# A decoder layer on 8 cores: a fourth bank for the attention's scores, and the later norms' weights and biases turned into rows by TensorE

## The chip, the cores and the metric

The kernel runs on all 8 NeuronCores of one Trainium2 chip, each with its own program copy and its own inputs; no core talks to another. Each core has TensorE (PE, which multiplies matrices into 8 banks of PSUM), VectorE (DVE), ScalarE (ACT), GpSimd (POOL) and SyncE (SP), here the queue that issues every DMA. The metric is the device time of the slowest core, in microseconds (us).

## What is computed

One layer: a SwiGLU half-step, a gated merge of two sparse attentions, and a second SwiGLU half-step, each modulated by the condition `c` and followed by a layer norm. 512 tokens of width 1024. Cut to what matters here:

```python
x = layer_norm(ALPHA * x + 0.5 * g1 * swiglu(modulate(x, sh1, sc1), ffn1_w_in, ffn1_w_out), ln1_g, ln1_b)
h = modulate(x, sh2, sc2) @ w_mix_in              # queries, keys, values, gates
ya, yb = dsa_mixer(...), nsa_mixer(...)           # softmax(q @ k.T * scale) @ v, masked
merged = sigmoid(gm_a) * (ya @ w_br_a) + sigmoid(gm_b) * (yb @ w_br_b)
x = layer_norm(ALPHA * x + g2 * (merged @ w_mix_out), ln2_g, ln2_b)
f2 = swiglu(modulate(x, sh3, sc3), ffn2_w_in, ffn2_w_out)
x = layer_norm(ALPHA * x + 0.5 * g3 * f2, ln3_g, ln3_b)
```

## The kernel before

Every core computes the first half-step and the keys for all 512 tokens (its own 64 tokens stand last), and from the queries on only its own 64. The weights come as a **stream** of 192 units of 512 KB (128 x 1024 f32), issued in one fixed order by SP (L406) into a ring of SBUF buffers `raw...`. A unit is issued as soon as the unit that held its buffer before has been used. New buffers join the ring as other tiles die: `inputs`, `sources`, `tmp` (after the attention) and `merged` (one buffer, once the gated branches are read).

The order on each engine is written out by hand. From about 480 us on it is:

- **Attention** (`scores`, `turns`, `values` on PE; `maxima`, `factors` on DVE; `exps`, `turned_copy` on ACT). There are 12 items in 6 pairs. PE writes the scores of item i into `bank[i % 3]`, DVE takes their maximum, ACT their exponential, DVE scales, PE turns four 128x128 blocks, ACT copies them out, PE multiplies by the values. `scores(p)` waits for `exp_done >= 2p - 1` (L735 and on), since its second bank was read by item 2p - 2.
- **Branches and merge**: units `br` (L546), then `by_rows` (L814) turns the residual `res` and the gate column of `mod` into rows: for each block of 128 columns one matmul with the identity, 8 in all, whose left side is a column repeated 64 times. ACT copies each result into SBUF (`rest`, `gate_rows`). `gate_b` is the sigmoid of `bank[7]`, taken by ACT behind the attention (L1042). Then the units `mo` into `bank[1]`.
- **Norm 2** (`own_norm(0)`): DVE makes z (L1467, L1468), ACT squares it (L1118), PE adds up (L837), DVE makes `zn` (L1484), PE turns it (L557), DVE and ACT make `us`, the input of the second half-step.
- **Second half-step**: 22 pairs of units `hid2` in 6 strips, then 11 pairs `out2` into `bank[1]`. `own_pair` (L546) uses two units at once, 4 matmuls a pair (8 in the last, narrow strip). The trace records each f32 matmul twice, so a pair is x8.
- **Norm 3** (`own_norm(1)`) on DVE, ACT and PE, and the store.

The rest of norm 2 (`rest`, L1492 and L1493) and norm 3 (L1471, L1501, L1505) need ln2_g, ln2_b, ln3_g and ln3_b as rows of 512, the same on 64 partitions. They are the tile `rows`, 128 x 4 x 512 f32, loaded by two DMAs (L399) of one DRAM row of 8 KB each, repeated over 64 partitions. SP issues them once `m_gated` and the last branch unit are through, ahead of the unit in `raw_merged`. The same numbers also lie in `vec`, loaded at the start, as columns (index `V_LN`).

Of the kernel before, what the change touches and what calls it, by code (L numbers as in the profile page):

```python
# [29 lines left out]
P = 128  # L30
# [134 lines left out]

def decoder_layer(nc, x_t, c_row, w_ada_t, vecs, consts, rope_tab, small_w, ln_rows, stream, out):
    ctx = ExitStack()
    with ctx:
# [38 lines left out]
        def at(name, kb, shape, dt=F32):  # L207
# [52 lines left out]
        rest = at("rest", 62, [P, W])  # L260
        rows = at("rows", 88, [P, 4, W])
        gate_rows = at("gate_rows", 100, [P, 2, W])
# [55 lines left out]
        y_ready = sem("y_ready")  # L318
        gates_ready = sem("gates_ready")

        m_gated, m_turned, m_ready = (sem(n) for n in ("m_gated", "m_turned", "m_ready"))
        rows_loaded, rest_made, rest_ready, gate_row_made, gate_row_ready = (
            sem(n) for n in ("rows_loaded", "rest_made", "rest_ready", "gate_row_made", "gate_row_ready"))
        z_ready, zsq_ready, own_stats, own_var, own_std, own_normed = (
# [181 lines left out]
        def _(pe):  # L506
# [212 lines left out]
            def scores(p):  # L719

                kind, half = PAIRS[p]
                m = int(kind != "a")
                keys = {"s": roped[0], "w": roped[1], "a": k_a}[kind]
                if p == 0:
                    pe.wait_ge(v_read, 2)
                    pe.wait_ge(q_roped, 2)
                else:
                    pe.wait_ge(exp_done, 2 * p - 1)
                if p == 1:
                    pe.wait_ge(kv_up_read, 1)  # L730
                if half == 0:
                    pe.wait_ge(key_roped, {"s": 1, "w": 3, "a": 4}[kind])
                if p == 4:
                    pe.wait_ge(q_roped, 3)
                    pe.wait_ge(mask_ready, 1)  # L735
                for g in range(2):
                    for n in range(2):
                        mm(bank[(2 * p + g) % 3][rows_of(n), :], q_f[m][rows_of(g), 2 * half + n, :], keys[rows_of(g), :],  # L738
                           start=True, stop=False)
                for g in range(2):  # L740
                    ps = bank[(2 * p + g) % 3]
# [90 lines left out]
            gate_row(1, 8)  # L832

            def own_norm_stats(p):
# [15 lines left out]

            for s, (_, w) in enumerate(STRIPS2):
                if s >= 2:
                    pe.wait_ge(h_read, s - 1)
                for i in range(DC * w // UW):
                    if s == 0:
                        pe.wait_ge((u3_front, u3_back)[i % 2], i // 2 + 1)
                    own_pair(U[("hid2", s, i, 0)], U[("hid2", s, i, 1)], H_BANK[s % 2], us3, i, DC, w)
                    if s and i == 0:
                        turn_hidden(s - 1)
            for i in range(FC * W // UW):  # L860
                if i == 1:
# [6 lines left out]
        def _(act):  # L868
# [170 lines left out]

            def gate_sigmoid(m):  # L1040
                act.wait_ge(units_done, U[("gm", m, 3, 1)] + 1)
                nc.scalar.activation(gates[m][:, :], bank[7][:, :], ACT.Sigmoid).then_inc(gates_ready, 1)  # L1042

            gate_sigmoid(1)
            act.wait_ge(strip_turned, 2)
# [26 lines left out]


            act.wait_ge(cs_max, 1)
            nc.scalar.activation(cmp_p[:, :, :], cmp_s[:, :, :], ACT.Exp).then_inc(cs_exp, 1)

            def exps(i):
                act.wait_ge(max_done, i + 1)
                if i >= PROBS:
                    act.wait_ge(t_done, i - PROBS + 1)  # L1080
                nc.scalar.activation(probs[i % PROBS][:, :], bank[i % 3][:, :], ACT.Exp, bias=nmax[:, i % 4:i % 4 + 1],
                                     accum_out=sums[:, i:i + 1]).then_inc(exp_done, 1)
# [22 lines left out]
            y_move(0)  # L1105
            gate_sigmoid(0)

# [24 lines left out]
            copy(gate_rows[:, 1, :], bank[3][:, :]).then_inc(gate_row_ready, 1)  # L1132


            def gated(s):
# [6 lines left out]
            for s, (_, w) in enumerate(STRIPS2):  # L1142
                if s:
                    gated(s - 1)
                act.wait_ge(units_done, U[("hid2", s, DC * w // UW - 1, 1)] + 1)
                if s >= 2:
# [7 lines left out]
        def _(dve):  # L1154
# [274 lines left out]
            def maxima(i):  # L1429
                dve.wait_ge(s_done, i + 1)  # L1430
                if i >= 4:
                    dve.wait_ge(exp_done, i - 3)
                nc.vector.tensor_reduce(nmax[:, i % 4:i % 4 + 1], bank[i % 3][:, :], AX, ALU.max, negate=True).then_inc(max_done, 1)

# [28 lines left out]
            def own_norm(p, last_unit):  # L1463
# [5 lines left out]
                if p:  # L1469
                    dve.wait_ge(z_ready, 2)  # L1470
                    mark(tt(zg[:, :], z[:, :], rows[:, 2, :], ALU.mult))  # L1471
                dve.wait_ge(own_stats, p + 1)
# [18 lines left out]
            dve.wait_ge(rows_loaded, 32)  # L1491
            step(stt(out=rest[:, :], in0=zn[:, :], scalar=ALPHA, in1=rows[:, 0, :], op0=ALU.mult, op1=ALU.mult))  # L1492
            mark(stt(out=rest[:, :], in0=rows[:, 1, :], scalar=ALPHA, in1=rest[:, :], op0=ALU.mult, op1=ALU.add))  # L1493

# [5 lines left out]
            own_norm(1, UNITS - 1)  # L1500
            mark(stt(out=zg[:, :], in0=rows[:, 2, :], scalar=st[:, 2:3], in1=zg[:, :], op0=ALU.mult, op1=ALU.add))  # L1501
            by_std(1)
            for n in range(2):
                half = slice(n * W // 2, (n + 1) * W // 2)
                stt(out=zsq[:, half], in0=zg[:, half], scalar=st[:, 6:7], in1=rows[:, 3, half], op0=ALU.mult, op1=ALU.add)\  # L1505
                    .then_inc(final_ready, 1)


def _layout(inputs, np):
# [28 lines left out]
    in2, out2 = f["ffn2_w_in"][0], strips(f["ffn2_w_out"][0], W)  # L1538
    ln_rows = np.stack([f[k][0].reshape(2, W) for k in ("ln2_g", "ln2_b", "ln3_g", "ln3_b")], 1)
    cols = {n: strips(x, width)[0] for n, x, width in (("qi", qi, NI * HD), ("qb", qb, W), ("qa", qa, W))}  # L1540
# [42 lines left out]
    def pe(v):  # L1583
# [10 lines left out]
        "small_w": c(small_w),  # L1594
        "ln_rows": c(ln_rows),
        "stream": stream,
# [47 lines left out]
```

## Time and profile before

| | us |
|---|---|
| median of 3 runs | 623.89 |
| lowest and highest | 622.03, 624.31 |
| the profiled execution's own time | 621.58 |
| its span on the slowest core (core 0) | 619.7 |
| PE busy, of the span of core 0 | 571.3 (92%) |
| DVE / ACT / POOL busy | 337.1 / 204.2 / 42.8 |
| DMA moved | 143.67 MB |

The span runs from the first to the last instruction of a core. Busy shares are averages over stages with different limits: the chain of waits and the windows tell what a stage waits for. The printed end of a matmul is modelled, so neighbours overlap.

### The profile page before, as it was taken

What the parts mean: (1) busy time and instruction counts of PE and PEld (TensorE: products, weight loads), DVE (VectorE), ACT (ScalarE), POOL (GpSimd) and SP (SyncE); (2) the same over time, 40 slices, a digit from 0 to 9 for tenths busy, and PEclk for the clock granted to TensorE, in tenths of its full rate; (3) what the DMA queues carried; (4) which work ended last, traced back from release to release, by engine and by line L of the source; (5) the groups of instructions that cost most, each with busy time, mean ns of one, the idle gap of its engine ahead of it and who ended that gap; (6) DMA issues with size and microseconds to landing.
All of it is one profiled execution on the core that took longest, in us unless ns stands there. A gap on an engine that the chain in (4) does not pass through costs nothing.

```text
span 619.7 us, 6914 instructions; the slowest of 8 cores (612.9 to 619.7 us)
## 1 busy us (share of the span) xinstructions
PE 571.3 (92%) x2667; PEld 400.7 (65%) x2667; DVE 337.1 (54%) x526; ACT 204.2 (33%) x314; POOL 42.8 (7%) x46
## 2 busy tenths in 40 slices
PE   2998999999999999999999999299989989799995
PEld 0876788888888888888888787186545445333421
DVE  2767555656565556656556477855689382310002
ACT  3344553211232322122232335476224465321200
POOL 0000000000000000000000000843720000000000
PEclk9999999999999999999999999689979999989998
DMA  7999944754665666566476222336849999999992
GB/s 198 345 291 328 330 158 170 260 179 173 237 238 183 246 231 204 189 238 237 159 250 236 102 103 102 136 89 222 315 133 284 336 344 319 330 297 331 345 313 92
DMA packets 40228, 143.67 MB, mean 232 GB/s; under 512 B 4610, under 2 KB 4866, under 8 KB 40068
## 3 DMA queue, kind: packets, MB, share of 16 engines
q1 hardware_dynamic: 40196, 143.23, 68.5%
q8 instruction: 21, 0.34, 0.2%
q14 instruction: 11, 0.09, 0.1%
HBM read 142.95 MB, written 0.26 MB: 231 GB/s over the span
## 4 chain that ended last, share of the span: by engine, by line
PE 79%; DVE 4%; DMA 3%; ACT 3%; issue 2%; DVEq 0%; SPq 0%; ACTq 0%
PE bank L523 18%; PE bank L525 18%; PE bank L524 18%; PE bank L546 14%; DMA raw<-stream 3%; PE bank L689 1%; PE bank L759 1%; PE bank L777 1%; PE bank L738 1%; PE bank L617 1%; DVE xa L1321 1%; PE bank L618 1%; PE bank L557 1%; PE bank L619 1%; ACT w_hi L879 1%
## 5 line engine op out<-in xcount | busy, mean ns | idle before, releaser
L1174 DVE TENSOR_TENSOR w_lo<-raw,w_hi 128x1024 fp32r<-128x1024 f32 x71 | 86.8, 1225 | 122.2 <-ACT w_hi L879 122.2
L879 ACT ACTIVATE w_hi<-raw 128x1024 fp32r<-128x1024 f32 x75 | 79.1, 1057 | 186.7 <-PE bank L525 173.4
L523 PE MATMUL bank<-u_hi,w_hi 128*128 128x512 f32 x336 | 131.4, 391 | 0.7 <-ACT tmp L935 0.7
L524 PE MATMUL bank<-u_lo,w_hi 128*128 128x512 f32 x336 | 130.8, 389 | 0.0
L525 PE MATMUL bank<-u_hi,w_lo 128*128 128x512 f32 x336 | 130.7, 389 | 0.0
L1197 DVE SCALAR_TENSOR_TENSOR ada<-ada,c_act 128x1024 f32<-128x1024 f32 x72 | 86.3, 1218 | 7.1 <-ACT c_act L926 6.9
L523 PEld LDWEIGHTS bank<-u_hi,w_hi 128*128 128x128 f32 x336 | 63.0, 188 | 17.8 <-issue 3.6
L525 PEld LDWEIGHTS bank<-u_hi,w_lo 128*128 128x128 f32 x336 | 63.1, 188 | 13.2
L524 PEld LDWEIGHTS bank<-u_lo,w_hi 128*128 128x128 f32 x336 | 63.1, 188 | 12.9
L523 PE MATMUL bank<-h_hi,w_hi 128*128 128x512 f32 x176 | 69.1, 393 | 1.2 <-DVE h_lo L1254 1.1
L525 PE MATMUL bank<-h_hi,w_lo 128*128 128x512 f32 x176 | 68.5, 389 | 0.0
L524 PE MATMUL bank<-h_lo,w_hi 128*128 128x512 f32 x176 | 68.5, 389 | 0.0
L523 PEld LDWEIGHTS bank<-h_hi,w_hi 128*128 128x128 f32 x176 | 33.0, 188 | 10.0 <-DVE h_lo L1254 2.4
L525 PEld LDWEIGHTS bank<-h_hi,w_lo 128*128 128x128 f32 x176 | 33.0, 188 | 7.0
L524 PEld LDWEIGHTS bank<-h_lo,w_hi 128*128 128x128 f32 x176 | 33.0, 188 | 6.8
L454 POOL TENSOR_TENSOR xa<-xa,tmp 128x512 f32<-128x512 f32 x8 | 11.4, 1459 | 317.0 <-ACT tmp L879 317.0
L546 PE MATMUL bank<-raw,us 128*64 128x512 f32 (+1 forms) x124 | 33.1, 584 | 0.0
L573 PE MATMUL bank<-u_hi,w_hi 128*128 128x512 f32 x64 | 18.3, 432 | 12.1 <-ACT w_hi L879 12.1
L879 ACT ACTIVATE h_hi<-tmp 128x512 fp32r<-128x512 f32 x22 | 13.9, 633 | 37.6 <-DVE tmp L1250 37.6
L577 PE MATMUL bank<-u_lo,w_hi 128*128 128x512 f32 x64 | 25.4, 397 | 0.0
L578 PE MATMUL bank<-u_hi,w_lo 128*128 128x512 f32 x64 | 25.3, 395 | 0.0
L573 PEld LDWEIGHTS bank<-u_hi,w_hi 128*128 128x128 f32 x64 | 12.6, 205 | 18.3 <-ACT w_hi L879 15.8
(261 smaller groups left out, 625.2 us busy)
## 6 DMA issues: line engine op xcount, KB each, us to landing
raw<-stream SPq DMA_DIRECT2D x127, 512.0 KB, 8.2
ada<-w_ada_t SPq DMA_DIRECT2D x72, 512.0 KB, 5.6
raw_inputs<-stream SPq DMA_DIRECT2D x20, 512.0 KB, 17.4
raw_xa<-stream SPq DMA_DIRECT2D x16, 512.0 KB, 13.4
raw_hidden<-stream SPq DMA_DIRECT2D x12, 512.0 KB, 13.1
raw_sources<-stream SPq DMA_DIRECT2D x8, 512.0 KB, 17.6
raw_tmp<-stream SPq DMA_DIRECT2D x8, 512.0 KB, 14.4
xa<-x_t SPq DMA_DIRECT2D x8, 256.0 KB, 9.4
```

The source lines that it names most:

```text
L454: tt(xa[:, k, :], xa[:, k, :], tmp[2][:, :], ALU.subtract).then_inc(centred, 1)
L523: mm(psum[:, :], hi[:, w], x_hi[:, k, :], start=k == 0, stop=False)
L524: mm(psum[:, :], hi[:, w], x_lo[:, k, :], start=False, stop=False)
L525: last = mm(psum[:, :], lo[:, w], x_hi[:, k, :], start=False, stop=k == count - 1)
L546: last = mm(psum[rows_of(half), :w], x[:, k, :], raw[SLOT[u]][:, j * w:(j + 1) * w], start=k == 0, stop=k == chunks - 1)
L557: last = nc.tensor.transpose(to[:, c * P:(c + 1) * P], src[:, c * P:(c + 1) * P], ident)
L573: mm(bank[j][:, :], hi[:, cols[j]], u_hi[:, k, :], start=k == 0, stop=False)
L577: mm(bank[j][:, :], hi[:, cols[j]], u_lo[:, k, :], start=False, stop=False)
L578: last = mm(bank[j][:, :], lo[:, cols[j]], u_hi[:, k, :], start=False, stop=k == DC - 1)
L879: return nc.scalar.activation(to, of, ACT.Copy, scale=scale)
L1174: tt(lo[:, :], raw[SLOT[u]][:, :], hi[:, :].bitcast(F32), ALU.subtract).then_inc(lo_ready, 1)
L1197: nc.vector.scalar_tensor_tensor(out=w, in0=w, scalar=1.0, in1=c_act[:, :], op0=ALU.mult, op1=ALU.mult, accum_out=mod[:, a:a + 1]).then_in ...
```

## The change

**Four score banks.** The scores of item i go into `S_BANK[i % 4]`, the banks 0, 1, 2 and 7. `scores(p)` now waits for `exp_done >= 2p - 2`, and for p = 1 for `gate_read` instead: bank 7 held the sum for `gate_b`. ACT therefore copies that sum into `gates[0]` ahead of the attention, and takes the sigmoid in place behind it, where it took it before.

**Rows by PE.** The two DMAs `rows`, their DRAM tensor and `rows_loaded` go. PE makes each of the four rows with `by_rows` from a column of `vec` (`norm_row`): row 0 behind the second gate row, rows 1 and 2 behind the statistics of norm 2, row 3 ahead of strip 1 of the second half-step. ACT copies each out of its bank (7, 2, 1, 3) into `norm_rows`, which lies where `rows` lay. PE waits for `rows_ready` before it writes the banks of rows 1 and 2 again.

```diff
+        S_BANK = [bank[0], bank[1], bank[2], bank[7]]
...
-                    for s in range(2):
-                        sp.dma_start(rows[rows_of(s), :, :], ln_rows[s].partition_broadcast(T)).then_inc(rows_loaded, 16)
...
+                elif p == 1:
+                    pe.wait_ge(kv_up_read, 1)
+                    pe.wait_ge(gate_read, 1)
                 else:
-                    pe.wait_ge(exp_done, 2 * p - 1)
-                if p == 1:
-                    pe.wait_ge(kv_up_read, 1)
+                    pe.wait_ge(exp_done, 2 * p - 2)
...
+            def norm_row(n):
+                if n == 2:
+                    pe.wait_ge(z_ready, 1)
+                if n == 3:
+                    pe.wait_ge(gate_row_ready, 2)
+                by_rows(ROW_BANK[n], lambda k: vec[:, V_LN + (2 + n) * DC + k:V_LN + (2 + n) * DC + k + 1].to_broadcast([P, T])).then_inc(row_made, 1)
+
+            norm_row(0)
...
             own_norm_stats(0)
+            norm_row(1)
+            norm_row(2)
...
+                if s == 1:
+                    pe.wait_ge(rows_ready, 2)
+                    norm_row(3)
...
+            act.wait_ge(units_done, U[("gm", 0, 3, 1)] + 1)
+            copy(gates[0][:, :], bank[7][:, :]).then_inc(gate_read, 1)
             act.wait_ge(cs_max, 1)
             nc.scalar.activation(cmp_p[:, :, :], cmp_s[:, :, :], ACT.Exp).then_inc(cs_exp, 1)
...
+            def row_copy(n):
+                act.wait_ge(row_made, n + 1)
+                copy(norm_rows[:, n, :], (bank[7], bank[2], bank[1], bank[3])[n][:, :]).then_inc(rows_ready, 1)
```

SP's queue around the two DMAs, where the kernel waits for the gated branches; before:

```order
91-239 L406 DMA raw_54<-stream 128x1024
92-240 L406 DMA raw_55<-stream 128x1024
93-241 L406 DMA raw_inputs_68<-stream 128x1024
94:242 L399 DMA rows<-ln_rows 64x2048 x2
95-243 L406 DMA raw_merged_86<-stream 128x1024
96-244 L406 DMA raw_inputs_69<-stream 128x1024
97-245 L406 DMA raw_inputs_70<-stream 128x1024
```

and now:

```order
92-240 L405 DMA raw_55<-stream 128x1024
93-241 L405 DMA raw_inputs_68<-stream 128x1024
94:242 L405 DMA raw_merged_86<-stream 128x1024
95-243 L405 DMA raw_inputs_69<-stream 128x1024
96-244 L405 DMA raw_inputs_70<-stream 128x1024
```

The units keep their order; two transfers between them are gone, and `rows_loaded` with them.

PE in norm 2, between the last unit of `mo` and the first of the second half-step (`us_151` is its input, L557 and L556 the turning of `zn`); before:

```order
191-1889 L546 MATMUL bank<-raw_inputs_76,ms 64x512
192:1890 L814 MATMUL bank<-con,mod 64x128 x8
193-1891 L837 MATMUL bank<-st,con 128x2
194-1892 L557 MATMUL bank<-con,zn 128x128 x4
195-1893 L546 MATMUL bank<-raw_inputs_77,us_151 64x512
```

and now:

```order
1889 L545 MATMUL bank<-raw_inputs_76,ms 64x512
1890 L814 MATMUL bank<-con,mod 64x128 x8
1891 L814 MATMUL bank<-con,vec 64x128 x8
1892 L848 MATMUL bank<-st,con 128x2
1893 L814 MATMUL bank<-con,vec 64x128 x16
1894 L556 MATMUL bank<-con,zn 128x128 x4
1895 L545 MATMUL bank<-raw_inputs_77,us_151 64x512
```

8 matmuls came in ahead of the statistics and 16 behind them, in front of the turning of `zn`. The other 8 stand 16 stream matmuls further on.

ACT just ahead of the attention; now:

```order
208 L896 ACTIVATE kcmp<-bank 128x64
209 L896 ACTIVATE v_cmp<-bank 32x64 x4
210 L896 ACTIVATE gate_b<-bank 128x512
211 L1091 ACT_TABLE_LOAD
212 L1091 ACTIVATE cmp_p<-cmp_s 128x128
213 L1097 ACTIVATE tmp_93,sums<-bank,nmax 128x512
```

The row of `gate_b` is new there; the rest is as before, and the table load for the exponential now stands behind it.

## Rows read from the trace of the kernel before

**Rows 1.** Spans and mean granted clock of three cores.
```profile
core 0: 619.7 us, clock 0.976
core 4: 617.2 us, clock 0.978
core 7: 619.1 us, clock 0.984
```

**Rows 2.** Page, 40 equal slices of core 0: DMA busy tenths.
```profile
DMA  7999944754665666566476222336849999999992
```

**Rows 3.** Chain of waits from 590 us, core 0: start, length, what.
```profile
591.64 18.49 DMA raw<-stream
...
610.17 1.95 PE bank L546 x6
```

**Rows 4.** Windows of core 0: stretch, busy by engine, PEclk, DMA share, GB/s.
```profile
484.00:541.00 57.00, 49.19 (x409) 25.60 (x405) 22.66 (x65) 26.90 (x63) 0.00 (x0) 1.00 1.00 333
541.00:555.00 14.00, 13.50 (x58) 4.72 (x60) 1.90 (x6) 4.25 (x9) 0.00 (x0) 0.88 1.01 272
555.00:604.00 49.00, 47.77 (x230) 16.75 (x226) 2.91 (x7) 6.07 (x12) 0.00 (x0) 1.00 1.00 334
```

**Rows 5.** The same window on core 4.
```profile
541.00:555.00 14.00, 13.53 (x58) 4.75 (x60) 2.91 (x7) 4.25 (x9) 0.00 (x0) 0.88 1.00 315
```

**Rows 6.** The same window on core 7.
```profile
541.00:555.00 14.00, 14.00 (x62) 4.59 (x60) 0.88 (x2) 3.12 (x6) 0.00 (x0) 0.89 1.01 240
```

**Rows 7.** Instructions of tile `rows`, core 0: durations in ns, first and last start.
```profile
L399 SPq DMA_DIRECT2D rows<-ln_rows x2: 664/924/1183, 528.7 to 529.5; - x2
...
DMA to landing us min/median/max: 19.8/22.3/24.7
```

**Rows 8.** Who waited for whom from 470 us, SP's queue: total, times, longest.
```profile
SPq L406 <- PE bank L546: 41.4, 26, 8.3
```

**Rows 9.** Chain of waits of the whole span: a strip of `hid2`, and two pairs of `out2`.
```profile
560.85 7.02 PE bank L546 x32
...
587.64 3.63 PE bank L546 x16
```

**Rows 10.** Line L546 from 590 us: what ended PE's idle time, us and times.
```profile
  DMA raw<-stream: 5.4, 6
  DMA raw_tmp<-stream: 2.0, 3
```

**Rows 11.** Timeline of the attention's start: start, length, instruction, [idle before, releaser].
```profile
490.94 1.94 PE L546 MATMUL bank<-raw,us 128*64 128x512 f32 x8
...
492.00 1.28 ACT L1075 ACT_TABLE_LOAD   x1
...
494.35 0.31 ACT L1075 ACTIVATE cmp_p<-cmp_s 128x128 f32<-128x128 f32 x1 [1.06 <-DVE cmp_s L1418]
...
496.05 1.09 PE L738 MATMUL bank<-roped,q_f 64*64 64x512 f32 x8 [1.38 <-ACT tmp L1081]
...
499.48 0.63 PE L759 MATMUL bank<-con,tmp 128*128 128x128 f32 x4 [1.70 <-ACT cmp_t L879]
...
503.46 1.09 PE L738 MATMUL bank<-roped,q_f 64*64 64x512 f32 x8 [0.92 <-ACT tmp L1081]
```

**Rows 12.** Timeline of norm 2, same columns.
```profile
536.26 1.04 PE L814 MATMUL bank<-con,mod 128*64 128x128 f32 x16
...
538.88 0.35 PE L837 MATMUL bank<-st,con 128*128 128x2 f32 x2 [1.58 <-ACT zsq L1118]
...
541.03 0.66 PE L557 MATMUL bank<-con,zn 128*128 128x128 f32 x4 [1.80 <-DVE zn L1484]
...
544.44 0.58 ACT L879 ACTIVATE gate_rows<-bank 128x512 f32<-128x512 f32 x1
```

**Rows 13.** Windows of core 0, columns as in Rows 4.
```profile
539.10:542.50 3.40, 1.13 (x8) 0.66 (x9) 2.23 (x9) 1.07 (x4) 0.00 (x0) 1.00 1.01 311
542.50:545.90 3.40, 3.40 (x10) 0.98 (x8) 0.11 (x1) 2.49 (x5) 0.00 (x0) 0.50 1.09 281
```

More of the change, by code:

```diff
@@ L163, with decoder_layer @@
 ARENA = 191
-def decoder_layer(nc, x_t, c_row, w_ada_t, vecs, consts, rope_tab, small_w, ln_rows, stream, out):
+def decoder_layer(nc, x_t, c_row, w_ada_t, vecs, consts, rope_tab, small_w, stream, out):
     ctx = ExitStack()
@@ L260, in decoder_layer @@
         rest = at("rest", 62, [P, W])
-        rows = at("rows", 88, [P, 4, W])
+        norm_rows = at("norm_rows", 88, [P, 4, W])
         gate_rows = at("gate_rows", 100, [P, 2, W])
@@ L318, in decoder_layer @@
         y_ready = sem("y_ready")
-        gates_ready = sem("gates_ready")
+        gate_read, gates_ready = sem("gate_read"), sem("gates_ready")
         m_gated, m_turned, m_ready = (sem(n) for n in ("m_gated", "m_turned", "m_ready"))
-        rows_loaded, rest_made, rest_ready, gate_row_made, gate_row_ready = (
-            sem(n) for n in ("rows_loaded", "rest_made", "rest_ready", "gate_row_made", "gate_row_ready"))
+        row_made, rows_ready, rest_made, rest_ready, gate_row_made, gate_row_ready = (
+            sem(n) for n in ("row_made", "rows_ready", "rest_made", "rest_ready", "gate_row_made", "gate_row_ready"))
         z_ready, zsq_ready, own_stats, own_var, own_std, own_normed = (
@@ L737, in scores @@
                     for n in range(2):
-                        mm(bank[(2 * p + g) % 3][rows_of(n), :], q_f[m][rows_of(g), 2 * half + n, :], keys[rows_of(g), :],
+                        mm(S_BANK[(2 * p + g) % 4][rows_of(n), :], q_f[m][rows_of(g), 2 * half + n, :], keys[rows_of(g), :],
                            start=True, stop=False)
                 for g in range(2):
-                    ps = bank[(2 * p + g) % 3]
+                    ps = S_BANK[(2 * p + g) % 4]
                     if kind == "a":
@@ L832, in _ @@
             gate_row(1, 8)
+            ROW_BANK = (bank[7], bank[2], bank[1], bank[3])
+            def norm_row(n):
[5 more added lines that the diff above has]
+            norm_row(0)
             def own_norm_stats(p):
@@ L859, in _ @@
                         turn_hidden(s - 1)
+            pe.wait_ge(rows_ready, 3)
             for i in range(FC * W // UW):
@@ L1038, in _ @@
                 nc.scalar.activation(gate_sw[rows, :, :], gates_of[rows, 1:, :, o], ACT.Sigmoid).then_inc(small_read, 1)
[L1040 to L1044, printed above, removed]
+            act.wait_ge(units_done, U[("gm", 1, 3, 1)] + 1)
+            nc.scalar.activation(gates[1][:, :], bank[7][:, :], ACT.Sigmoid).then_inc(gates_ready, 1)
             act.wait_ge(strip_turned, 2)
@@ L1080, in exps @@
                     act.wait_ge(t_done, i - PROBS + 1)
-                nc.scalar.activation(probs[i % PROBS][:, :], bank[i % 3][:, :], ACT.Exp, bias=nmax[:, i % 4:i % 4 + 1],
+                nc.scalar.activation(probs[i % PROBS][:, :], S_BANK[i % 4][:, :], ACT.Exp, bias=nmax[:, i % 4:i % 4 + 1],
                                      accum_out=sums[:, i:i + 1]).then_inc(exp_done, 1)
@@ L1105, in _ @@
             y_move(0)
-            gate_sigmoid(0)
+            act.wait_ge(gate_read, 1)
+            nc.scalar.activation(gates[0][:, :], gates[0][:, :], ACT.Sigmoid).then_inc(gates_ready, 1)
             act.wait_ge(rest_made, 1)
@@ L1132, in _ @@
             copy(gate_rows[:, 1, :], bank[3][:, :]).then_inc(gate_row_ready, 1)
+            def row_copy(n):
+                act.wait_ge(row_made, n + 1)
+                copy(norm_rows[:, n, :], (bank[7], bank[2], bank[1], bank[3])[n][:, :]).then_inc(rows_ready, 1)
+            for n in range(3):
+                row_copy(n)
             def gated(s):
@@ L1144, in _ @@
                     gated(s - 1)
+                if s == 1:
+                    row_copy(3)
                 act.wait_ge(units_done, U[("hid2", s, DC * w // UW - 1, 1)] + 1)
@@ L1432, in maxima @@
                     dve.wait_ge(exp_done, i - 3)
[L1433 removed]
+                nc.vector.tensor_reduce(nmax[:, i % 4:i % 4 + 1], S_BANK[i % 4][:, :], AX, ALU.max, negate=True).then_inc(max_done, 1)
             def factors(i):
@@ L1470, in own_norm @@
                     dve.wait_ge(z_ready, 2)
-                    mark(tt(zg[:, :], z[:, :], rows[:, 2, :], ALU.mult))
+                    dve.wait_ge(rows_ready, 4)
+                    mark(tt(zg[:, :], z[:, :], norm_rows[:, 2, :], ALU.mult))
                 dve.wait_ge(own_stats, p + 1)
@@ L1490, in _ @@
                     u3.then_inc(u3_front, 1)
-            dve.wait_ge(rows_loaded, 32)
-            step(stt(out=rest[:, :], in0=zn[:, :], scalar=ALPHA, in1=rows[:, 0, :], op0=ALU.mult, op1=ALU.mult))
-            mark(stt(out=rest[:, :], in0=rows[:, 1, :], scalar=ALPHA, in1=rest[:, :], op0=ALU.mult, op1=ALU.add))
+            dve.wait_ge(rows_ready, 2)
+            step(stt(out=rest[:, :], in0=zn[:, :], scalar=ALPHA, in1=norm_rows[:, 0, :], op0=ALU.mult, op1=ALU.mult))
+            mark(stt(out=rest[:, :], in0=norm_rows[:, 1, :], scalar=ALPHA, in1=rest[:, :], op0=ALU.mult, op1=ALU.add))
             for s, (_, w) in enumerate(STRIPS2):
@@ L1500, in _ @@
             own_norm(1, UNITS - 1)
-            mark(stt(out=zg[:, :], in0=rows[:, 2, :], scalar=st[:, 2:3], in1=zg[:, :], op0=ALU.mult, op1=ALU.add))
+            mark(stt(out=zg[:, :], in0=norm_rows[:, 2, :], scalar=st[:, 2:3], in1=zg[:, :], op0=ALU.mult, op1=ALU.add))
             by_std(1)
@@ L1504, in _ @@
                 half = slice(n * W // 2, (n + 1) * W // 2)
-                stt(out=zsq[:, half], in0=zg[:, half], scalar=st[:, 6:7], in1=rows[:, 3, half], op0=ALU.mult, op1=ALU.add)\
+                stt(out=zsq[:, half], in0=zg[:, half], scalar=st[:, 6:7], in1=norm_rows[:, 3, half], op0=ALU.mult, op1=ALU.add)\
                     .then_inc(final_ready, 1)
@@ L1538, in _layout @@
     in2, out2 = f["ffn2_w_in"][0], strips(f["ffn2_w_out"][0], W)
-    ln_rows = np.stack([f[k][0].reshape(2, W) for k in ("ln2_g", "ln2_b", "ln3_g", "ln3_b")], 1)
     cols = {n: strips(x, width)[0] for n, x, width in (("qi", qi, NI * HD), ("qb", qb, W), ("qa", qa, W))}
@@ L1635 @@
     nc = bacc.Bacc("TRN2", target_bir_lowering=False)
-    names = ("x_t", "c_row", "w_ada_t", "vecs", "consts", "rope_tab", "small_w", "ln_rows", "stream")
+    names = ("x_t", "c_row", "w_ada_t", "vecs", "consts", "rope_tab", "small_w", "stream")
     args = [nc.dram_tensor(k, maps[0][k].shape, mybir.dt.from_np(maps[0][k].dtype), kind="ExternalInput").ap() for k in names]
```

1 line of the change is left out of this document (removed).

## The prediction

> **What bounds the kernel now.** I read the spans of all cores first: they differ by some us and all show nearly the full clock, so core 0, the slowest, can stand for the rest [rows 1]. Next the chain of waits, from its end. The last matmuls of L546 end at 610.17 + 1.95 = 612.1 [rows 3]; the 7.6 us from there to the end of the span, norm 3 and the store, are left alone by the change. Ahead of it stands one DMA, a unit of the stream, issued at 591.64 and 18.49 us on its way [rows 3]. A unit of 524 KB is 1.57 us of traffic at the 333.5 GB/s of the windows on both sides [rows 4], so 18.49 us are a backlog of about 12 units: the queue is full, and the last unit lands when everything ahead of it has. The slices of the page say since when: the DMA engines are at 9 tenths or more from about 480 us to 605 [rows 2]. From there on the end of the kernel is the start of that stretch, plus its bytes over its rate, plus the last matmuls (1.95 us) and the 7.6 us. PE, at 92% the busiest engine of the page, is not the bound in this stretch: L546 waits 5.4 + 2.0 us for units from 590 us on [rows 10].
>
> **What the two row transfers cost the queue.** They are issued at 528.7 and 529.5 and land 19.8 and 24.7 us later [rows 7], so they move at about 541 to 555 us. The windows show 333 GB/s before that stretch, 334 after it, and 272 in it, with the DMA engines as busy (1.01) as on both sides [rows 4]. Two terms:
> - their own bytes: 2 x 64 x 8 KB = 1.05 MB, at 333.5 GB/s 3.14 us;
> - the lower rate while they move: 14.0 x (1 - 272 / 333.5) = 2.58 us.
>
> Together 5.7 us on core 0. On core 7 the window shows 240 GB/s [rows 6]: 14.0 x (1 - 240 / 333.5) + 3.14 = 7.1 us. On core 4 it shows 315 [rows 5]: 0.8 + 3.14 = 3.9 us. That the low rate belongs to these transfers is my reading of where it lies (after an equal load on both sides, on every core looked at); nothing else in the queue changes there.
>
> **Part 1: the transfers go.** All units behind them land earlier by their price, as the queue stays full: the last unit was issued 18.49 us before it landed, and with 5.7 us less there still are 12.8 us, 8 units, ahead of it. SP does wait for buffers that PE frees (41.4 us in 26 waits, [rows 8]), but into a full queue. So the last unit lands 5.7 us earlier on core 0, and its last matmul ends at 612.1 - 5.7 = 606.4.
>
> **Is PE ready by then?** A strip of 4 pairs takes 7.02 us without waits [rows 9], 1.755 a pair. At 587.64 PE begins the second and third of the 11 pairs of `out2`, behind the last turning of a strip, and at 591.3 it has them done [rows 9]; the other 8 take 14.0 us, so PE alone would end at 605.3 (the waits of [rows 10], 7.4 us, give 604.7). What the change adds to PE or takes from it moves this number, and counts only beyond 606.4:
> - Row 0 (8 matmuls, 16 recorded, 1.04 us as the gate row, [rows 12]) lies between that gate row and the statistics. The gate row starts at 536.26 and the statistics at 538.88 after 1.58 us of idle time: cover enough, nothing.
> - Rows 1 and 2, an estimated 1.8 us (each is printed as 1.04, and printed ends overlap the next start, so 0.9 each from start to start), lie in the 1.80 us before the turning of `zn` [rows 12]: a fit with nothing to spare, 0 to 0.3 us; I take 0.1.
> - Row 3, ahead of strip 1, has no cover: 0.9 us.
> - ACT's copies, 4 x 0.58 us [rows 12], start at 544.44 behind the inputs of the half-step and would end at 546.8 with the gate row's; the next thing ACT does is to copy strip 0, which cannot end before 541.7 + 7.0 = 548.7. PE wants the rows' banks again only in strip 1. So the copies and the wait for `rows_ready` are hidden. DVE's `rest` no longer waits for a DMA; nobody waited for it.
>
> **Part 2: four score banks.** The trace shows the wait that goes twice: 1.38 us at 496.05 and 0.92 us at 503.46 [rows 11]. Behind the first PE next stands 1.70 us at 499.48 for the copy of `cmp_t` by ACT, which hangs on the chain of DVE and ACT and not on the scores; so the 1.38 us turn into a longer wait there, worth 0. Behind the second PE is busy, so 0.9 us stay. The bounds are 0 and 2.3. Against it stands the new copy on ACT, 0.6 us ahead of the exponential's table load. That load ran at 492.00 in ACT's idle time; now it stands behind the copy, which waits for the last gate unit (490.94 + 1.94 = 492.9, [rows 11]), and 0.6 + 1.28 us from there end at 494.8 where `cmp_p` began at 494.35: up to 0.5 us later, of which DVE's first maximum covers most; 0.1 us. `scores(1)` waits for the copy, which is done at 493.5; PE is then still at `scores(0)`, which itself starts after 492.9 and takes 1.09. Net for PE: -0.8 us. But all this lies inside the stretch in which the DMA queue is full, and moves no unit: the units that PE needs next landed long ago, and the ones that end the kernel come by their bytes. Its worth now is 0, as long as the queue ends last.
>
> **Sum.** PE alone: 605.3 + 0.1 + 0.9 - 0.8 = 605.5. The queue: 606.4. The queue still ends last, by 0.9 us. Spans: core 0 619.7 - 5.7 = 614.0, core 4 617.2 - 3.9 = 613.3, core 7 619.1 - 7.1 = 612.0. The slowest stays core 0, 5.7 us shorter, so the profiled execution's 621.58 would be 615.9. The median of the runs was 2.3 us above that execution, so 623.89 - 5.7 = **618.2 us**. Bounds of this case: 3.9 (core 4's price) to 7.1 (core 7's), so 616.8 to 620.0. Chance 0.55.
>
> **Rivals.**
> *The transfers cost only their bytes.* The low rate might be contention from the other cores at that time, who would still stream. Then only 3.1 us go: 620.8. For it: with 8 cores at one stage, all slow down together. Against it: the rate falls just where the rows move, with an equal load around it. The bytes' time is within 0.5% by a hair. Chance 0.13, half of it on either side of that line. The Trainium skill says, on the page "HBM Reference", section "Specifications (TRN2)", that the two cores of a domain share its bandwidth and that each gets about 358 GB/s when both stream. By that rule every byte has one price, and 1.05 MB would be 2.9 us; the 333 GB/s around the stretch agree with it as a ceiling, the 272 and 240 in it speak against it as a price.
>
> *PE takes over.* The second window of norm 2 is at clock 0.50 (1.2 GHz) after a stretch in which PE was busy 1.13 of 3.40 us [rows 13]. If rows 1 and 2 ran at that clock, 1.8 us would be 3.5, of which 1.7 stick out in front of `zn`; with row 3, and nothing won in the attention, PE ends at 605.3 + 1.7 + 0.9 = 607.9, 4.2 us before now: 619.7. Chance 0.12.
>
> *More than the sum.* The new matmuls fill just the idle stretch behind which the clock fell. If it stays at 2.4 GHz there, PE gets back 1.7 us (half of the 3.4) and would end at 603.8; if the queue gives up core 7's 7.1 us and more on every core, the end is 603.8, 8.3 us earlier: 615.6. Chance 0.12.
>
> *It doesn't do what it says.* The time of the transfers goes, but units are then issued late, since PE frees their buffers no earlier (the 26 waits), and the queue runs empty in between. The full queue at 591.64 speaks against it. Within 0.5%, about 623. Chance 0.04.
>
> *Slower.* The mechanism is PE's clock in the second half-step. Each further stretch of 3.4 us at 0.50 costs PE 1.7 us; before there is one. PE has 612.1 - 605.5 = 6.6 us to give. The fifth such stretch behind norm 2 would make it slower than before, and six in all give 605.5 + 10.2 = 615.7, 3.6 us late: 627.5. Nothing in the order calls for them, as PE has more to do than before where it idled. Chance 0.04.
>
> **How the numbers follow.** A measurement of this kernel can tell about 0.5%, 3.1 us, from no change. Faster by more than that: 0.55 + 0.12 + 0.12 and a part of the bytes' rival, less what lies above 620.8 in my own case, gives 0.82. Within: 0.14, the rest of these and the fourth rival. Slower: 0.04. The range for 8 in 10 takes in my case, the PE rival, the bytes' rival up to just above its 620.8 and the better half of the fast one: 615.3 to 621.0.
>
> **What would show it.** In the trace after: no window from 530 us to the end below 320 GB/s while the DMA share is 1.00; the last unit landing at about 604, with the last DMA still in the chain and 12 to 14 us on its way. If PE, not a DMA, stands in the chain just ahead of norm 3, PE took over. If a window of the same stretch still shows 270 GB/s, the bytes' rival holds. In the attention the wait of L738 for the exponential should be gone, and `scores(1)` should stand right behind `scores(0)`. The clock in the second window behind norm 2 tells whether it fell. The prediction fails if the rate of the stream depends on something else than the rows, or if PE's stretch at half clock grows.

## The result, and the profile after

The changed kernel takes 616.47 us (median of five) against 623.63; the ratio on record is 0.9901, 95% interval 0.9875 to 0.9926 (the two medians alone give 0.9885). It is 1% faster, and the time lies inside the range. One of the five executions, of 676.42 us, had one die at a lower clock; such executions count in this median, but in none of the ratios and spans by core here and below. The profiled execution took 616.47 us against 621.58, 5.1 us less. The mean span of the eight cores fell from 617.1 to 612.0 us, also 5.1.

The spans of the changed kernel; core 2 is now the slowest, not core 0:

```profile
core 0: 613.8 us, clock 0.976
...
core 2: 614.0 us, clock 0.981
...
core 7: 608.2 us, clock 0.987
```

The page of the changed kernel, on core 2: PE's granted clock and the DMA engines in 40 slices, and the traffic. It moved 142.63 MB, 1.04 less than before, and the DMA engines are at 9 tenths from the same slice on as in [rows 2].

```profile
PEclk9999999999999999999999999779979999999998
DMA  7989944855764665666577333308749999999993
...
DMA packets 40069, 142.63 MB, mean 232 GB/s; under 512 B 4578, under 2 KB 4834, under 8 KB 40036
```

The windows that answer to [rows 4] (engines in the order PE, PE loads, DVE, ACT, POOL; then the clock, the DMA share, GB/s). Core 2, then core 0 for the second of [rows 4], then core 7 for [rows 6]:

```profile
484.00:541.00 57.00, 52.49 (x459) 28.57 (x455) 23.05 (x66) 27.76 (x65) 0.00 (x0) 1.00 1.00 328
541.00:555.00 14.00, 13.81 (x78) 5.41 (x80) 2.44 (x6) 5.94 (x13) 0.00 (x0) 1.00 1.01 343
555.00:604.00 49.00, 48.77 (x237) 17.47 (x234) 1.99 (x5) 6.07 (x12) 0.00 (x0) 1.00 0.97 322
```
```profile
541.00:555.00 14.00, 13.53 (x101) 6.57 (x103) 3.96 (x12) 6.27 (x14) 0.00 (x0) 1.00 1.01 336
```
```profile
541.00:555.00 14.00, 14.00 (x80) 5.41 (x78) 1.44 (x3) 2.50 (x6) 0.00 (x0) 1.00 1.01 343
```

The stretch in which the rows moved ran at 272 and 240 GB/s on cores 0 and 7, and runs at 336 and 343 now. PE is no longer at half clock for a part of it either: 1.00 in place of 0.88.

The end of the chain of waits, on core 2, as [rows 3]:

```profile
587.40 17.31 DMA raw<-stream
...
604.76 1.95 PE bank L545 x6
```

and on core 0:

```profile
584.75 3.59 PE bank L545 x24
588.34 0.37 PE bank L556 x2
588.71 17.85 PE bank L545 x80
606.63 0.70 DVE z L1493
```

On core 2 the queue still ends last: the last unit is under way for 17.31 us, and from 588 us on L545 waits 3.0 us for units. On core 0 the chain names PE: a single run of 80 matmuls leads up to norm 3, and L545 waits 0.3 us for units there (7.4 before, [rows 10]). But that one wait is for the last unit. It was issued at 586.9 and landed 17.7 us later, at 604.6, and this is where its weights are loaded, behind those of the other unit of the pair:

```profile
604.14 0.14 PEld L545 LDWEIGHTS bank<-raw,hs 128*64 128x64 f32 x1 [0.29 <-issue]
604.61 0.19 PEld L545 LDWEIGHTS bank<-raw,hs 128*64 128x64 f32 x3 [0.33 <-DMA raw<-stream]
```
```profile
DMA to landing us min/median/max: 17.6/17.6/17.7
```

The last pair begins at 604.14; at the printed 1.94 us of a pair [rows 11] it would end at about 606.1 without this wait, and it ends at 606.56. So the queue ends last on core 0 too, by about 0.5 us. On all eight cores the first matmul on the last unit starts 0.04 to 0.05 us after the unit has landed.

Why PE came so close to the queue on core 0 is seen in the attention. PE's timeline on core 0 of the changed kernel, as [rows 11]:

```profile
494.70 1.09 PE L738 MATMUL bank<-roped,q_f 64*64 64x512 f32 x8
...
499.71 1.08 PE L759 MATMUL bank<-con,tmp 128*128 128x128 f32 x4 [2.73 <-ACT cmp_t L896]
500.72 1.99 PE L738 MATMUL bank<-roped,q_f 64*64 64x512 f32 x8
```

The second scores follow the first without a wait, but behind them stands one wait of 2.73 us for the copy of `cmp_t`, where there had been two, of 1.38 and 1.70. Behind it the same matmuls take 1.99 us in place of 1.09: the clock is halved. The windows show it on core 0 and not on core 3:

```profile
499.00:506.00 7.00, 6.29 (x30) 3.10 (x30) 3.83 (x11) 3.27 (x10) 0.00 (x0) 0.54 1.01 346
```
```profile
499.00:506.00 7.00, 7.00 (x59) 3.77 (x57) 6.05 (x18) 5.15 (x14) 0.00 (x0) 1.00 1.01 353
```

From here on I call the time from PE's first matmul of L788 to the first of the units `br` "the attention". Before the change it takes 26.69 us on all eight cores. Now it takes 25.82 on four of them, and 27.46 to 28.44 on the other four, where the clock fell.

### The profile page after: what moved, and what is told of

Read it like the earlier page. It is cut to its first block, busy times and chain, and to the rows that moved or that the text cites. A ratio compares the mean times of both kernels' runs of the same rounds, so it can differ in the third digit from the quotient of the medians.

```text
span 614.0 us, 7047 instructions; the slowest of 8 cores (608.2 to 614.0 us)
## 1 busy us (share of the span) xinstructions
PE 571.6 (93%) x2731; PEld 403.9 (66%) x2731; DVE 337.1 (55%) x526; ACT 206.8 (34%) x319; POOL 42.6 (7%) x46
## 2 busy tenths in 40 slices
DMA packets 40069, 142.63 MB, mean 232 GB/s; under 512 B 4578, under 2 KB 4834, under 8 KB 40036
## 4 chain that ended last, share of the span: by engine, by line
PE 80%; DMA 5%; DVE 5%; ACT 2%; issue 1%; DVEq 0%; ACTq 0%
PE bank L522 19%; PE bank L524 18%; PE bank L523 18%; PE bank L545 13%; DMA raw<-stream 3%; DMA ada<-w_ada_t 2%; PE bank L688 1%; PE bank L759 1%; PE bank L777 1%; PE bank L738 1%; PE bank L616 1%; DVE xa L1347 1%; PE bank L814 1%; PE bank L617 1%; PE bank L618 1%
## 5 line engine op out<-in xcount | busy, mean ns | idle before, releaser
L522 PEld LDWEIGHTS bank<-u_hi,w_hi 128*128 128x128 f32 x336 | 63.1, 188 | 17.7 <-issue 3.6
L545 PE MATMUL bank<-raw,us 128*64 128x512 f32 (+1 forms) x124 | 33.1, 584 | 0.0
```

The lines of the kernel that those rows point to most:

```text
L522: mm(psum[:, :], hi[:, w], x_hi[:, k, :], start=k == 0, stop=False)
L545: last = mm(psum[rows_of(half), :w], x[:, k, :], raw[SLOT[u]][:, j * w:(j + 1) * w], start=k == 0, stop=k == chunks - 1)
```

## The experiments

Each kernel was run against the kernel before on the same chip. This was not the chip of the first result: the first eight kernels ran on a second chip, in two groups of four, and the last three on a third, each group with its own runs of the kernel before. On both chips many cores show a granted clock of 0.81 from about 547 us on, and the mean clocks of the kernel before fall there as well; PE then ends last on them whatever the queue does, which pulls all ratios towards 1. So I read the spans by core: those with a mean clock of at least 0.968, and those below it, each by its median. A third measure is "40 units": from the landing of unit 151 to that of the last, mean of the cores of the profiled execution. It shows what the queue has to carry. On the first chip it was 68.4 before and 63.3 after, 5.1 us.

| kernel | ratio to before [95%] | cores at 0.968 or more, us | cores below, us | 40 units, us |
|---|---|---|---|---|
| before (with each group) | | 619.5, 619.2, 619.0 | 622.3, 622.6, 622.9 | 68.4 |
| `rows_only` | 0.9930 [0.9896, 0.9965] | 613.2 | 621.4 | 64.1 |
| `banks_only` | 1.0004 [0.9977, 1.0031] | 618.9 | 623.2 | 69.7 |
| `rows_spread` | 0.9979 [0.9953, 1.0005] | 619.0 | 622.4 | 69.2 |
| `rows_4k` | 0.9999 [0.9976, 1.0023] | 619.0 | 622.4 | 68.9 |
| `rows_unit` | 0.9991 [0.9961, 1.0021] | 616.5 | 622.2 | 67.4 |
| `after_again` (the change) | 0.9959 [0.9910, 1.0008] | 613.4 | 621.5 | 64.1 |
| `cmp_t_early` | 0.9947 [0.9911, 0.9983] | 613.3 | 619.6 | 63.3 |
| `rows_late` | 0.9986 [0.9947, 1.0025] | 613.8 | 623.0 | 64.0 |
| `halved_units` | 0.9971 [0.9936, 1.0005] | 615.6 | 622.7 | 66.5 |
| `after_third` (the change) | 0.9937 [0.9892, 0.9981] | 613.9 | 621.6 | 63.4 |
| `cmp_t_again` | 0.9915 [0.9875, 0.9955] | 613.7 | 620.1 | 64.0 |

Each median of the third column stands for 22 to 64 core spans, that of the kernel before for 74 to 114. The fourth column stands on fewer: 6 spans for `rows_late`, 10 each time for the change, 16 to 60 for the others. The 68.4 of the kernel before is of the first chip; every value of the last column is the mean of the eight cores of one profiled execution (in `halved_units` it is the same over cores 4 to 7 alone, which kept the full clock).

### One part alone

`rows_only`: the rows by PE, the scores in three banks as before.

```diff
-                    for s in range(2):
-                        sp.dma_start(rows[rows_of(s), :, :], ln_rows[s].partition_broadcast(T)).then_inc(rows_loaded, 16)
...
+            norm_row(0)
```

> The rows made by PE, the scores in three banks as before. If the queue of transfers sets the end and the two row transfers are its price (the theory), the whole gain is here: ratio to before 0.989 to 0.992, the last unit lands about 6 us earlier, and the attention still takes 26.7 us from the first compressed score to the first branch unit on every core, with no stretch at half clock in it. If the fourth bank carries part of the gain (rival), this kernel is slower than the change by 1 us or more. If the merged wait of PE in the attention (2.7 us in one piece, and half clock behind it on four cores of the change) costs time, this kernel is faster than the change by up to 1 us.

`banks_only`: the four banks, the rows by DMA as before.

```diff
+        S_BANK = [bank[0], bank[1], bank[2], bank[7]]
...
-                    pe.wait_ge(exp_done, 2 * p - 1)
+                    pe.wait_ge(exp_done, 2 * p - 2)
```

> Four score banks, the rows loaded by the two transfers as before. Theory: within 0.3% of before, since the queue sets the end; on cores where the clock stays up the attention is 0.9 us shorter and PE only waits longer for the last units. On cores where it falls to half in the attention (expected on some of the eight, since PE waits 2.7 us in one piece), the attention is 28.4 us and not 26.7, and PE still waits for the queue at the end. Rival (the fourth bank is worth its 0.9 us at the end): 0.9985, not to be told from no change by the time alone, but the last unit would land 0.9 us earlier.

Measured: `rows_only` has the whole gain, 619.5 to 613.2 us on the cores at full clock, as much as the change has (613.4). Its ratio, 0.9930, is just outside the 0.989 to 0.992 expected, with two of its profiled cores at 0.81. `banks_only` has none to be told from noise (618.9, 0.6 us less), and 0.9 us more than before on the cores below (623.2). The windows of `rows_only` on core 0 show the queue without the plateau:

```profile
541.00:555.00 14.00, 14.00 (x80) 5.37 (x78) 1.81 (x3) 4.90 (x9) 0.00 (x0) 1.00 1.00 337
555.00:600.00 45.00, 44.71 (x222) 15.96 (x218) 1.99 (x5) 6.08 (x12) 0.00 (x0) 1.00 1.00 327
```

With three banks the attention stays at 26.69 us on seven of eight cores. With four, in `banks_only`, it takes 25.82 on two and 27.45 to 28.44 on six. Core 0 of `banks_only`, inside it:

```profile
498.00:505.00 7.00, 6.11 (x30) 3.10 (x30) 3.84 (x11) 3.26 (x10) 0.00 (x0) 0.54 1.00 327
```

So the four banks win 0.87 us where the clock stays, and lose 1.75 where it falls for 6.8 us.

### Why the rows moved so slowly

Three ways to load the same rows, each in the kernel before with its three score banks, so that only the transfers differ. `rows_spread`: the DRAM tensor holds each row 64 times over, so that no address is read twice. `rows_4k`: the source is repeated as before, in four transfers of 64 partitions by 4 KB.

```diff
-                        sp.dma_start(rows[rows_of(s), :, :], ln_rows[s].partition_broadcast(T)).then_inc(rows_loaded, 16)
+                        sp.dma_start(rows[rows_of(s), :, :], ln_rows[rows_of(s)]).then_inc(rows_loaded, 16)
```
```diff
+                    for h in range(2):
+                        for s in range(2):
+                            sp.dma_start(rows[rows_of(s), 2 * h:2 * h + 2, :], ln_rows[s, 2 * h:2 * h + 2].partition_broadcast(T)).then_inc(rows_loaded, 16)
```

> The kernel before, but the DRAM tensor holds the row 64 times, so each of the 64 partitions reads its own 8 KB: same bytes, same packets, same place, no address read twice. If the repeated read is what lowers the rate, the window in which the rows move goes back to about 333 GB/s, the price falls from 6 us to 3.1 us, and the time is 2.5 to 3 us below before (0.995 to 0.996). If the low rate comes from the large packets or from the place in the program (rivals), it stays at 240 to 315 GB/s and the time at before's.

> The kernel before, but the rows come in four transfers of 4 KB per partition instead of two of 8 KB, still one DRAM row repeated 64 times. If the packets of 8 KB cause the low rate (rival), this gives 2.5 to 3 us as the spread source would: 0.995 to 0.996. If the repeated read causes it, nothing changes: within 0.3% of before.

Both causes are refuted: 619.0 us in each, 0.5 below the kernel before, where 2.5 to 3 were expected. Core 4 of `rows_spread`, then core 4 of `rows_4k`:

```profile
544.00:550.00 6.00, 6.00 (x30) 1.77 (x26) 0.00 (x0) 0.60 (x1) 0.00 (x0) 1.00 1.02 227
```
```profile
544.00:550.00 6.00, 6.00 (x26) 1.89 (x24) 0.00 (x0) 0.74 (x3) 0.00 (x0) 0.87 1.02 238
```

The rate sinks as before, whether or not the source is repeated and whatever the length of a row in a transfer. Each of the two alone leaves the other's suspect in (8 KB at a time in the first, the repeated source in the second); `halved_units` below has neither. What both kept is that a transfer writes 64 partitions. `rows_unit` has the bytes of `rows_spread` in two transfers of the shape of a stream unit, 128 partitions by 4 KB:

```diff
+                    for h in range(2):
+                        sp.dma_start(rows[:, 2 * h:2 * h + 2, :], ln_rows[h]).then_inc(rows_loaded, 16)
```

> The kernel before, with the same 1.05 MB of rows loaded as two transfers shaped like a unit of the stream: 128 partitions of 4 KB each, from a DRAM tensor that holds every partition's own copy. The two earlier variants (own copies, but 64 partitions of 8 KB; 64 partitions of 4 KB, repeated source) both kept the plateau of about 230 GB/s while the rows moved. New theory: a transfer into only 64 of the 128 partitions is what runs at two thirds of the rate. Then the plateau is gone here, the 40 units from unit 151 to the last take about 62.8 + 3.1 = 66 us instead of 68 to 69, and the time is up to 3 us below before where the queue ends last. Rival: the place in the program or the other cores make the plateau; then it stays and the 40 units take 68 to 69 us as before.

The plateau is gone, on core 7 for one:

```profile
541.00:555.00 14.00, 14.00 (x58) 4.51 (x56) 1.81 (x3) 1.18 (x3) 0.00 (x0) 0.85 1.00 336
```

The cores at full clock end at 616.5, which is 2.7 us earlier than the kernel before of the same group (619.2) and 3.1 later than the change (613.4); the bytes' term of the forecast was 3.14. The rows' price falls into the bytes and the 64 partitions, about half each.

The cross-test goes the other way: `halved_units` is the changed kernel, with four units of `hid2` loaded as two transfers of 64 partitions each. Not a byte is added.

```diff
-                sp.dma_start(raw[SLOT[u]][:, :], stream[u]).then_inc(raw_loaded[SLOT[u]], 16)
+                for part in ([rows_of(0), rows_of(1)] if u in HALVED else [slice(0, P)]):
+                    sp.dma_start(raw[SLOT[u]][part, :], stream[u][part]).then_inc(raw_loaded[SLOT[u]], 16)
```

> The change, with four neighbouring units of the stream (hid2, strip 3, pairs 2 and 3: 2.1 MB, about where the rows used to move) each loaded by two transfers of 64 partitions instead of one of 128; same bytes, nothing repeated. If 64 partitions are what lowers the rate (theory), a plateau of about 230 GB/s comes back for 7 to 9 us and the 40 units from unit 151 to the last take 3 to 6 us longer than in the change (67 to 69 us, where it has 63 to 64). If something about the rows themselves made it (rival), the 40 units stay at 63 to 64 us.

> The change itself again, as the reference of this call: 40 units in 63 to 64 us, half clock in the attention of about half of the cores.

Core 4 of `halved_units`, and of the change beside it (`after_third`):

```profile
541.00:555.00 14.00, 14.00 (x80) 5.37 (x78) 1.81 (x3) 4.14 (x10) 0.00 (x0) 1.00 1.03 262
```
```profile
541.00:555.00 14.00, 13.53 (x102) 6.70 (x104) 3.83 (x12) 6.14 (x14) 0.00 (x0) 1.00 1.00 337
```

The rate drops from 337 to 262 GB/s (from 334, 329 and 331 to 258, 278 and 281 on cores 5 to 7) with the number of transfers doubled for these units and nothing else altered; `rows_spread` and `rows_unit`, with two transfers each, show that the number is not the cause. 40 units take 66.5 us in place of 63.4, a little under the 67 to 69 expected, and the cores at full clock end 1.7 us later (615.6 against 613.9). The half of the partitions in a transfer is shown as the cause, from both sides. The Trainium skill tells it on the page "SBUF — State Buffer", section "Door 1: The DMA port swizzle (why `[64,N]` ≈ `[32,N]`)": partitions 0 to 63 reach 8 of the 16 ports of SBUF, for which it gives about 218 GB/s, and by its section "Can I just issue two DMAs to hit both halves?" a second transfer to the other half does not make up for it. The rates of 227 and 238 GB/s above are near it, with the DMA share at 1.02; that the ports are the reason, no run here shows.

### The clock in the attention and in norm 2

`cmp_t_early` is the change, with one copy of ACT moved ahead of the exponential of item 2, behind which it stood:

```diff
-                if i < N_ITEMS:
-                    exps(i)
                 if i == 2:
...
                     copy(cmp_t[:, :], bank[3][:, P:2 * P]).then_inc(cs_read, 1)
+                if i < N_ITEMS:
+                    exps(i)
```

> The change itself, on the same chip as the other three of this call, as their reference: 0.988 to 0.992 of before; on some cores the granted clock is 0.5 for 3.4 or 6.8 us in the attention and the attention is 27.5 to 28.4 us there, on the others 25.8.

> The change, with ACT copying cmp_t ahead of its third exponential instead of behind it. PE waits 2.7 us in one piece for that copy in the change. Theory: the copy is ready 1.0 to 1.5 us earlier, PE's idle stretch is 1.2 to 1.7 us, the attention takes about 25 us and the clock stays up in it on more cores; where PE ends last (cores that had the half clock) the end comes up to 2.6 us earlier, where the queue ends last nothing changes, so the time is 0 to 1.5 us below the change. Rival (the stretch is bound by the chain of exponentials and maxima on ACT and DVE): the attention stays at 25.8 us or more, and the clock falls as often.

> The change with cmp_t copied ahead of the third exponential, once more beside the change: attention 24.5 us on most cores. On cores whose queue ends last it is worth nothing, on cores whose PE ends last 1.3 to 3.9 us, so the time is 0 to 2 us below the change's.

The change itself came out at 0.9959 and 0.9937 here, where 0.988 to 0.992 was expected of `after_again`: its cores at 0.81 end at about 621.5.

PE's timeline on core 0 of `cmp_t_early`: the wait is 1.34 us, and the turning behind it at full clock (0.63):

```profile
496.70 0.63 PE L759 MATMUL bank<-con,tmp 128*128 128x128 f32 x4 [1.34 <-ACT cmp_t L896]
```

| clock fell in the attention | cores |
|---|---|
| three banks, waits of 1.38 and 1.70 us (`before` and four kernels) | 5 of 40 |
| four banks, one wait of 2.73 us (six profiled executions) | 33 of 48 |
| four banks, `cmp_t` early, a wait of 1.34 us (`cmp_t_early`, `cmp_t_again`) | 5 of 16 |

The clock falls less often with the shorter wait, but 5 of 16 and 5 of 40 are too few to tell from each other. With `cmp_t` early the attention takes 24.52 us on six cores and 26.01 on the two others; in `cmp_t_again` five and three. The cores below full clock, where PE ends last, get 1.9 and 1.5 us of it (621.5 to 619.6, 621.6 to 620.1, each from only 10 spans of the change), the others nothing (613.4 to 613.3, 613.9 to 613.7), since the queue ends last there. Its ratios are 0.9947 and 0.9915, those of the change 0.9959 and 0.9937. Both times it is ahead and both times the intervals overlap. It is the best version of the study by the spans of the slow cores; that it beats the change as a whole is not shown.

`rows_late` is the change with rows 1 and 2 moved from norm 2 to the place of row 3, ahead of strip 1 (row 1 in bank 7 there, in place of bank 2), so that PE stands idle again in front of the turning of `zn`:

```diff
             own_norm_stats(0)
-            norm_row(1)
-            norm_row(2)
...
-                    norm_row(3)
+                    for n in range(1, 4):
+                        norm_row(n)
```

> The change, with rows 1 and 2 moved out of PE's idle time in norm 2 to the place of row 3, in front of strip 1. Theory: the clock falls to 0.5 for at least 3.4 us at the start of the second half-step as it did before the change, and the stretch from the first hid2 unit to the fifth pair of out2, 49.8 us in the change, takes 49.8 + 1.7 (clock) + 1.8 (two rows without cover) = 53.3 us; cores on which PE has less than 3.5 us to give end later, so the time is 0.5 to 3 us above the change. Rival (the clock would have stayed up anyway): 51.6 us.

Core 3 of `rows_late`, and core 3 of the change (`after_third`), just behind norm 2:

```profile
542.00:545.40 3.40, 3.11 (x10) 1.48 (x12) 1.10 (x4) 2.21 (x5) 0.00 (x0) 0.50 1.02 337
```
```profile
541.00:544.40 3.40, 2.93 (x16) 1.20 (x17) 1.10 (x4) 2.81 (x7) 0.00 (x0) 1.00 1.00 349
```

The half clock is back on five of the six cores 2 to 7. From the first pair of the second half-step to the fifth of `out2` PE takes 51.5 us where it stays away and 52.5 to 54.1 where it is back, against 49.79 in the change and 50.61 before. So the matmuls of rows 1 and 2 in norm 2 are what keeps the clock up there, on five cores of six. Four of the five take 52.5, not the 53.3 expected: about 1.4 us of the slow 3.4 us pass before the first pair, which starts at 543.40 on core 3. The spans show little of it: 613.8 against 613.4 at full clock, where the queue ends last, and 623.0 against 621.5 below, on 6 and 10 spans.

## Why the prediction was right, and where a step missed

**The full queue as the bound: right.** The mean span and the 40 units fell by the same, 5.1 us, and `rows_only` alone has the gain. One sign was read too simply: the last unit was to be 12 to 14 us on its way, and it is 17.31 us (core 2) and 17.7 us (core 0). The forecast left its issue at 591.64, but it was issued at 587.40 and 586.9, as the units before it were used up earlier too. SP's waits for the buffers PE frees fell from 41.4 us in 26 waits [rows 8] to

```profile
SPq L405 <- PE bank L545: 34.1, 24, 3.7
```

on core 2.

**The price of the transfers: right in kind, a little large.** The forecast took 5.7 us from core 0; 40 units show 5.1 as the mean of the cores, and the cores at full clock on the other chips about 6 (619.5 to 613.2). The two terms hold: 3.1 us for the bytes and 2.7 for the lower rate (`rows_unit`). The bytes' rival (-3.1, 620.8) is refuted by `rows_unit`, which moves the same bytes and still ends 2.7 us earlier. That the low rate belongs to the transfers was read from its place alone; its cause, 64 partitions in a transfer, was not named. The term came out right because it was read from windows that already held the effect.

**The prices by core: only in part.** The forecast took 5.7, 3.9 and 7.1 us from cores 0, 4 and 7. The 40 units fell by 6.3, 3.2 and 5.2 us there, but the spans by 5.9, 5.7 and 10.9, and that of core 5 not at all. The rest arose before unit 151 landed, and varies from one execution to the next: core 7 of the changed kernel ended between 608.2 and 616.1 us in four of them. So 3.9 and 7.1 are not borne out as bounds of the spans, and that the slowest core came out at 614.0, as forecast for core 0, is in part luck.

**The small steps in norm 2: right.** Row 0 costs nothing: it starts at 536.12, and the statistics still wait behind it. Rows 1 and 2 start at 538.16, take 1.97 us as printed, and the turning follows directly. The timeline of core 2, as [rows 12]:

```profile
536.12 1.04 PE L814 MATMUL bank<-con,vec 128*64 128x128 f32 x16
537.88 0.35 PE L848 MATMUL bank<-st,con 128*128 128x2 f32 x2 [0.71 <-ACT zsq L1135]
538.16 1.97 PE L814 MATMUL bank<-con,vec 128*64 128x128 f32 x32
540.06 0.66 PE L556 MATMUL bank<-con,zn 128*128 128x128 f32 x4
```

Row 3 takes 0.87 us for the 0.9. What the main case left out is the clock behind norm 2, which the fast rival had: it stays at 2.4 GHz on all cores, and the second half-step takes 0.82 us less (50.61 to 49.79) for 0.9 more. That is its 1.7 us.

**The step that missed: "the 1.38 us turn into a longer wait there, worth 0".** The wait came as told (2.73 us), and 0.92 us went at 503.46; the sum of -0.8 us for PE is what cores with an even clock show (26.69 to 25.82). But the longer wait isn't free: behind it the clock falls to 1.2 GHz on four of eight cores, and on five or six of eight in each later profile with that wait. Where that lasts 6.8 us, as on three cores of the first chip, the attention takes 28.44, 1.75 us longer than before instead of 0.87 shorter. I had this mechanism before me in norm 2 and had put it in two rivals, at norm 2 alone and not where the change itself made a wait longer.

**PE alone, 605.5, and the queue, 606.4.** On core 0 the attention gave +1.75 for -0.8, and the half-step -0.8 for +1.0. So PE alone would be 605.3 + 1.75 - 0.8 = 606.25, and about 606.1 by its last pair; the matmuls end at 588.71 + 17.85 = 606.56, behind the last unit. On core 2 they end at 604.76 + 1.95 = 606.7. The queue's 606.4 was good to 0.3 us, and it still ends last, on core 0 by 0.3 to 0.5 us in place of the forecast 0.9. The rival "PE takes over" did not come on this chip, but it came near, and by the clock in the attention, not by the rows' place in norm 2. That it didn't come is luck: the two misses, one up and one down, nearly cancel for PE. Had the clock fallen behind norm 2 as well, PE would end at 606.25 + 1.7 = 607.95, and core 0 1.4 us later. The median of 616.47 is 1.7 us under the forecast 618.2, which had added 2.3 us to the profiled execution; this time the profiled execution is the median.

**Two slips in the sums.** For the rival "slower", six slow stretches in all are five more than now, so 605.5 + 5 x 1.7 = 614.0 and not 615.7. The slices of [rows 2] show 9 tenths from the 31st on, that is from 465 us and not 480. Nothing else hangs on either.

**The others.** "Does nothing" and "slower" did not come. On the cores at 0.81 of the clock the gain is only 1.1 and 1.3 us (622.6 and 622.9 before, 621.5 and 621.6 now): where PE ends last anyway, the queue's 6 us are worth little. No row of the first chip showed such cores.

## What to carry to other kernels

When the DMA queue is full to the end, a transfer costs its bytes plus what it takes from the rate, so load constants with 128 partitions at a time or make them on an engine with time to spare: 1.05 MB in transfers of 64 partitions cost about 6 us here, in transfers of 128 about 3. Before merging two waits of PE into one, look at what follows: the engine may be slower behind it by more than the merge won, and moving the one small copy that ends the wait (25.82 to 24.52 us of attention) took more off it than the fourth bank (26.69 to 25.82), though neither is shown to shorten the whole. Read the end core by core, since after a gain on the queue some cores are bound by another engine.

## What was unexpected of the hardware

Behind the slow stretch the queue catches up: core 2 of the kernel before moved 200 GB/s and then 400, above the 334 of the stretches around.

```profile
542.00:550.00 8.00, 8.00 (x36) 2.52 (x32) 0.00 (x0) 1.47 (x4) 0.00 (x0) 0.88 1.02 200
550.00:556.00 6.00, 6.00 (x32) 2.20 (x30) 1.72 (x3) 0.38 (x1) 0.00 (x0) 1.00 1.03 400
```

So of 8.0 x (1 - 200 / 334) = 3.2 us lost, 6.0 x (400 / 334 - 1) = 1.2 us come back. In the same stretch cores 3 to 6 show 392 to 420 GB/s, the others 324 to 359. What lets it go beyond 334 is open.

The clock of 0.81 differs between cores of one die. In `rows_only` core 2 has it through the whole second half-step while core 0 of the same die is at 1.00 in the window shown above:

```profile
555.00:600.00 45.00, 45.00 (x192) 15.66 (x190) 1.99 (x5) 6.08 (x12) 0.00 (x0) 0.81 1.00 329
```

The Trainium skill, page "TensorE: Matmul & The Clock Gate", section "Seeing it yourself", has a limiter that takes a whole die to 13/16 of the clock. The value agrees (0.81); the extent does not in this run, where cores 2 and 3 end at 622.0 and 623.8 us and cores 0 and 1 at 613.3 and 609.8. It goes by pairs of cores instead: in all 233 executions on the second and third chip cores 0 and 1, 2 and 3, 4 and 5, and 6 and 7 lie on the same side of a mean clock of 0.968, but all four of a die in only 249 of 466 cases.
